# Moving a weight chunk and two band loads forward in the queues of one diffusion step

### What does this kernel compute?

```python
sh1, sc1, gt1, sh2, sc2, gt2 = modulation(c, ada_w[l], ada_b[l])       # silu(c) @ ada_w + ada_b
h = rmsnorm(x, norm1_g[l]) * (1 + sc1) + sh1
p = h @ w_in + b_in                                                    # mq mk mv mo mi mf | cb cc ch | nq nk nv | gates
y_ml = head_rms(mlstm_bidir(mq, mk, mv, ...)) * sigmoid(mo)            # 4 heads x 128
y_cv = cb * short_conv(cc * ch, cv_w)                                  # width 3, 512 channels
y_na = na_latent(nq, nk, nv, ctx_k, ctx_v, rpb)                        # 8 heads x 64, window 8 rows x 16 columns
x += gt1 * ((g0 * (y_ml @ w_pa) + g1 * (y_cv @ w_pb) + g2 * (y_na @ w_pc)) @ w_o)
x += gt2 * expert_choice_ffn(rmsnorm(x, norm2_g[l]) * (1 + sc2) + sh2, ...)   # 16 experts
```

### Which lines change?

The mq chunk of layer 0 is issued as the fourth transfer of weights (after three of `ada_w`) and was the seventh. Its split stands on GpSimd ahead of the five parameter loads and stood behind them. The two first band loads stand ahead of both splits of the cc chunks, and stood between them. The eight cc half units are done in attention steps 2 to 9, and were done in steps 1 to 8; ScalarE empties each of them one step after TensorE made it, as before, the last one behind the loop.

```diff
@@ block.sync
             for n in range(2 * ADA_FIRST):
-                if n == 6:
+                if n == 3:
                     load(0, R_MQ, rows_of(w_in[0, :, :], C_MQ))
@@ block.gpsimd
                 if l == 0:
+                    split(l, R_MQ, 1)
                     pool.wait_ge(ada_head_landed[2 * ADA_FIRST - 1], 16)
                     pool.dma_start(cst[:, K_COS:NCONST], const[:, K_COS:NCONST]).then_inc(params_in.sem, 16)
                 pool.dma_start(par[:, :], prm[l, :, NADA:]).then_inc(params_in.sem, 16)
...
                 if l == 0:
-                    split(l, R_MQ, 1)
                     pool.wait_ge(*h_split.at(l, KD))
                     split(l, R_MQ + 1, 1)
                 split(l, R_G, 1)
...
-                split(l, R_CONV, 1)
                 pool.wait_ge(*nv_stored[0].at(l, 3))
                 pool.wait_ge(*nv_stored[1].at(l, 2))
                 pool.sem_inc(pool_passed, 1)
...
                 band_load(0)
                 band_load(1)
-                split(l, R_CONV + 1, 1)
+                split(l, R_CONV)
                 for n in (2, 3):
                     pool.wait_ge(*att_ps.at(l, n))
                     pool.sem_inc(pool_passed, 1)
                     band_load(n)
@@ block.tensor, attention
                 def conv_piece(s, part):
 
-                    if not 1 <= s <= 2 * KB:
+                    if s < 2:
                         return
-                    i, half = (s - 1) // 2, (s - 1) % 2
+                    i, half = (s - 2) // 2, s % 2
                     if part == 0:
                         if i % 2 == 0 and half == 0:
                             cc_w[:] = split_chunk(l, R_CONV + i // 2)[1:]
-                        if s > 1:
-                            pe.wait_ge(*emptied(l, U_CC + s - 2))
+                        if s > 2:
+                            pe.wait_ge(*emptied(l, U_CC + s - 3))
@@ block.scalar, attention
                     exp(s, 0)
                     exp(s, 1)
-                    if s >= 2:
-                        empty_half(s - 2)
+                    if s >= 3:
+                        empty_half(s - 3)
                     exp(s, 2)
                     copy(s, 0)
                     exp(s, 3)
                     copy(s, 1)
+                empty_half(2 * KB - 1)
```

### What does the profiler show before the change?

How to read it: one execution, slowest core, us unless ns; L and a number is a source line. 1 busy time by engine, 2 the same in 40 slices (tenths; PEclk the granted TensorE clock), 3 DMA queues, 4 the chain that set the end, 5 groups by cost and what they waited for, 6 DMA issues and landing times.

```text
span 3065.2 us, 41344 instructions
## 1 busy us (share of the span) xinstructions
PE 2902.5 (95%) x17186; PEld 2361.0 (77%) x17186; DVE 1787.0 (58%) x2039; ACT 1370.4 (45%) x1759; POOL 544.6 (18%) x215
## 2 busy tenths in 40 slices
PE   3999899999989999999989999999999899999998
PEld 2969888888886666767669698899998667666665
DVE  3651334224427989898976513451242798989797
ACT  2153331111127777776761433301110777777775
POOL 2414223213220000000024143232332100000000
PEclk7989999999999999999999899999999999999999
DMA  8523446466526979897985234422343498989896
GB/s 247 98 28 69 97 93 176 151 169 175 157 84 236 341 275 350 280 343 275 345 267 97 28 69 91 91 47 46 79 83 117 154 347 288 349 276 346 284 336 233
DMA packets 333691, 583.84 MB, mean 190 GB/s; under 512 B 14208, under 2 KB 98176, under 8 KB 333376
## 3 DMA queue, kind: packets, MB, share of 16 engines
q1 hardware_dynamic: 291312, 500.21, 54.7%
q10 hardware_dynamic: 33888, 60.04, 6.0%
q0 software_dynamic: 8304, 20.95, 2.1%
HBM read 567.49 MB, written 9.45 MB: 188 GB/s over the span
## 4 chain that ended last, share of the span: by engine, by line
PE 83%; DMA 6%; DVE 4%; issue 2%; ACT 2%; SPq 1%; POOL 1%; DVEq 1%; POOLq 0%; ACTq 0%
PE ps L862 26%; PE ps L1370 10%; PE ps L1373 10%; PE ps L1378 10%; PE ps L826 6%; PE ps L906 3%; DMA ring<-w_down 2%; DMA arena<-ada_w 2%; PE ps L1287 2%; PE ps L1139 2%; PE ps L1120 1%; DMA arena<-nv_copy 1%; PE ps L1037 1%; PE ps L930 1%; DVE w_lo L2344 1%
## 5 line engine op out<-in xcount | busy, mean ns | idle before, releaser
L2344 DVE TENSOR_TENSOR w_lo<-ring,w_hi 128x2048 fp32r<-128x2048 f32 x256 | 584.1, 2288 | 100.3 <-ACT w_hi L1497 99.5
L1497 ACT ACTIVATE w_hi<-ring 128x2048 fp32r<-128x2048 f32 x256 | 486.4, 1909 | 72.7 <-DMA ring<-w_up 24.1
L862 PE MATMUL ps<-h_hi,w_hi 128*128 128x320 f32 x1632 | 509.6, 312 | 2.6 <-DVE arena L2105 2.0
L862 PE MATMUL ps<-h_lo,w_hi 128*128 128x320 f32 x1632 | 506.5, 310 | 0.0
L862 PE MATMUL ps<-h_hi,w_lo 128*128 128x320 f32 x1632 | 506.5, 310 | 0.0
L698 POOL CAST w_hi<-ring 128x2048 fp32r<-128x2048 f32 (+1 forms) x74 | 141.4, 1911 | 1432.8 <-PE ps L1378 644.5
L700 POOL TENSOR_TENSOR w_lo<-ring,w_hi 128x2048 fp32r<-128x2048 f32 (+1 forms) x74 | 344.9, 4661 | 76.4 <-issue 75.4
L1560 ACT ACTIVATE arena<-ps,par 128x640 f32<-128x640 f32 x80 | 63.4, 795 | 570.4 <-PE ps L862 541.9
L862 PEld LDWEIGHTS ps<-h_hi,w_hi 128*128 128x128 f32 x1632 | 308.5, 189 | 8.9 <-issue 6.1
L2344 DVE TENSOR_TENSOR w_third<-ring,w_third 128x2048 fp32r<-128x2048 f32 x128 | 293.1, 2290 | 34.8 <-ACT w_third L1497 33.8
L862 PEld LDWEIGHTS ps<-h_lo,w_hi 128*128 128x128 f32 x1632 | 308.4, 189 | 0.0
(11 more groups left out here) (334 smaller groups left out, 5490.8 us busy)
## 6 DMA issues: line engine op xcount, KB each, us to landing
ring<-w_gate SPq DMA_DIRECT2D x128, 1024.0 KB, 5.6
ring<-w_up SPq DMA_DIRECT2D x128, 1024.0 KB, 6.1
ring<-w_down SPq DMA_DIRECT2D x128, 1024.0 KB, 6.8
ring<-w_in SPq DMA_DIRECT2D x64, 1024.0 KB, 13.3
arena<-ada_w ACTq DMA_DIRECT2D x40, 1024.0 KB, 7.0
arena<-ada_w SPq DMA_DIRECT2D x8, 1024.0 KB, 16.3
arena<-biasT ACTq DMA_DIRECT2D x16, 512.0 KB, 8.7
ring<-w_o SPq DMA_DIRECT2D x8, 1024.0 KB, 11.7
```

Source lines behind the costliest of these rows:

```text
L862: last = pe.matmul(ps[:, bank(u) + half, 0:HALF], w[:, k, f0:f0 + P], a[:, k, at], start=(k == 0 and part == 0), stop=(k == KD - 1 and par ...
L1497: act.activation(w_his[g % NW], ring[:, ff_slot(l, g), :], ACT.Copy).then_inc(ff_hi_ready.sem, 1)
L2344: dve.tensor_tensor(w_los[g % NW], ring[:, s, :], w_his[g % NW].bitcast(F32), ALU.subtract).then_inc(slot_used[s], 1)
```

### What were the times without the change?

| | |
|---|---|
| Median of 3 runs | 3067.05 us (3057.0 to 3070.22) |
| Profiled execution | 3066.96 us, span 3065.2 us |
| TensorE matmuls, busy | 2902.5 us (95%) |
| VectorE / ScalarE / GpSimd, busy | 1787.0 (58%) / 1370.4 (45%) / 544.6 us (18%) |
| Chain that ended last | PE 83%, DMA 6%, DVE 4%, issue 2%, ACT 2% |
| Granted TensorE clock, 0 to 47 us / 47 to 64 us / 81 to 130 us | 0.87 / 0.50 / 1.00 |
| TensorE busy, 47 to 64 us / 375 to 383 us | 0.20 / 0.64 us |
| DMA from 375 to 383 us | 1.06 of 16 engines busy, 185 GB/s |

### What was expected?

TensorE sets the end, so only its idle stretches pay. Head -15.5 us plus 5 us lost in attention over both layers gave about 3057 us, a gain of 0.3%, range 3045 to 3069.

### Faster or slower?

Faster: a run takes 0.7% less time than it did.

| | before | after |
|---|---|---|
| Median of 6 runs | 3065.47 us (3053.93 to 3070.22) | 3040.37 us (3033.07 to 3049.87) |
| Ratio, 95% interval | | 0.993 (0.9909 to 0.9951) |
| Span of the profiled execution | 3065.2 us | 3042.3 us |
| TensorE matmuls, busy | 2902.5 us | 2907.7 us |

A forecast was written before the change was run, and what follows sets the result against it.

The forecast's parts named there:

- Head: Start of layer 0: the mq chunk, split ahead of the parameter loads, is ready before h; 15.5 us gained.
- First products: Layer 0 head: the 16.68 us of products of the first projection start at about 47 us instead of 63.84.
- second chunk's low half: Layer 0 head: the next mq chunk's subtraction, still behind the parameter loads, ends near 63.6 us at best, when needed.
- The charge of 1 us: Layer 0 head: 1 us lost because the freed slot sends 1 MB more against the parameter loads.
- Drain behind the bands: Attention: the first cc chunk, split behind the band loads, waits for them; its subtraction ends at 380.3 us.
- earlier issue of the bands: Attention, layer 0: bands can be issued once nv is stored, about 358.2 us instead of 362.65.
- Landing of the bands: Attention: without the ring load the bands land an estimated 17.5 us after issue, at 375.7 us.
- the forecast loss of 2.5: Attention: 385.5 against 382.36 us, some 3 us lost; 2.5 per layer with clock effects, 5 in all.
- the split's release of the ring load: Attention: the ring load released by the earlier split is absent while the bands land, estimated at 17.5 us.
- a landing in 12 us: Attention: if the bands land in 12 us, attention gains 2 us per layer and the time is about 3047 us.
- Matmuls moved behind the wait: Attention: 36 matmuls done before the wait now come after it, at most 6 us, about 5 at full pace.
- 1 given back: Attention: a fuller step 9 gives back 1 us of the some 3 us lost.

### Why was the prediction wrong?

The forecast was 3057 us, 3045 to 3069, most likely a change within 0.5%; the kernel takes 3040.4, a gain of 0.7%. The main cause of the outcome is two waits on GpSimd. GpSimd's split of a weight chunk is a cast, a drain (`pool.drain()` in the kernel) and a subtraction, which gives the low half that TensorE needs; behind loads that GpSimd had issued itself, the subtraction started only when they had landed. About two thirds of the gain is the first split of layer 0 (the mq chunk), which no longer stands behind the parameter loads: with this part of the change alone the kernel was 16.5 us faster. The rest is attention, 4.7 us in each layer of this trace (3.0 to 4.7 over three traces with the new order), because the loads of the first two bands no longer share the DMA engines with a 1 MB weight load: the subtraction behind them came 11.2 us after their issue in place of 23.7. The forecast had a gain for the first and a loss for the second.

- **Head, forecast 15.5 us gained: held, with terms that made up for each other.** The trace has 14.4 at the last nv store. First products were expected at 47 us and came at 44.78. The second chunk's low half was expected at 63.6, when TensorE would need it, and came at 63.8, but TensorE was through with the first chunk at 60.5 and waited 3.4 us. The granted clock over the next 5 us (63.9 to 69.0) was 0.67, 1.00 after that, and the 336 matmuls took 51.2 us in place of 49.4. The charge of 1 us for this was too small, the earlier start made up part of it. That the load came fourth instead of seventh played no part that shows: with the load put back to seventh and all else as changed, TensorE reached the second chunk at 63.7 and the last nv store stayed at 340.6.
- **Drain behind the bands, forecast to hold the first cc chunk (the weights of the pieces that TensorE does between attention's products): right in kind.** TensorE's wait moved from the band to the low half of this chunk, 3.4 and 2.4 us. The earlier issue of the bands was also right: 2.95 us after the last nv store (340.70 to 343.65) in place of 7.6.
- **Landing of the bands, estimated at 17.5 us from their issue to the subtraction: the step that failed.** It took 11.2 us, and 6.3 us per layer is nearly all of the 7.2 between the forecast loss of 2.5 and the gain of 4.7. The forecast did see that the split's release of the ring load would come later, but it gave the relief without a working; it named a landing in 12 us as a way to 3047 us. The views to work it out were in the trace of before: while the bands were landing the weight queue had 50.9% of the 16 engines for 23.8 us, 194 engine-us (share times 16 times window); the bands had 77 and the bias tables 83. Without the weights at most 160 were left, 10 us of 16 engines, plus the issue. The table of the profile before hides this: what it calls 1.06 of 16 engines busy is a share of 1.06 of all 16, so they had no time to spare.
- **The cause was shown both ways.** With the ring load held back until the bands had landed, and all else as before, the subtraction came 11.9 us after the issue, attention took 7.5 and 7.0 us less, and the kernel 17 us less. With a ring load put back beside the bands of the changed kernel it came after 18.0 us (19.4 in layer 1), and attention took 8.2 and 8.6 us more. At that landing time the changed order costs 3.5 and 3.9 us per layer against before; the forecast had worked out 2.5 for 17.5 us. So the sum behind the landing comes out about right.
- **Matmuls moved behind the wait, forecast to cost 5 us, with 1 given back: no separate run, and right only in total.** In layer 0 these 36 matmuls take about 6.8 us: twelve stand right behind the wait and take 3.31 us at half the clock, the other 24 come later at 1.76 us per twelve. Against that, the first products of the band, which had run at half the clock behind the longer wait of before, took 1.90 us in place of 3.97. From there to the convolution the 24 extra matmuls added 2.6 us instead of 3.5, so 0.9 was given back, as forecast. That the low clock cost about as much in one place as it gave back in the other is luck.

The Trainium skill, page "DMA: Bandwidth & Descriptors", section "Queues, rings and completion order", says that each DMA engine goes round-robin between the queue rows that have work for it, packet by packet. By that rule a band packet waits for weight packets in between without costing more itself. The traces agree as far as they go, since they do not show the order of the packets: the bands took 74 to 79 engine-us in the kernel before, in the changed one, and in each of the two with the ring load moved, while the subtraction came 11.2 to 23.7 us after their issue.

The bands' place ahead of the splits was not needed for this gain. Holding the ring load in the kernel before did more for attention (7.5 and 7.0 us) than the changed order did (4.7 and 4.7), because there the cc chunk was split already and TensorE waited for nothing. The two were not tried together.

### What carries over to other kernels?

When an instruction is moved ahead of a split, look at what that split releases as well as at what it delays: here the freed ring slot sent 1 MB into the path of the transfer that was waited for. Size a transfer under contention by the engine-us of each queue in its window, not by bytes: take the queue that will be gone out of the sum. And put GpSimd's own loads behind any split with a drain whose result is waited for; the gain of the head is this. Letting another queue issue them was not tried here.

### What did the runs show of the hardware?

- A drain on GpSimd behind DMA loads that it had issued lasted until they had landed: 12.96 us in the head, until 0.5 us after VectorE got the last parameter; 18 to 19 us behind the bands of the kernel before, 6.5 us in the changed one, where the slowest band load landed 21.3 and 8.5 us after its issue. Behind the next cast, with the bands landed, the gap was 0.16 us. That it is the drain itself and not something else in that place was not isolated.
- Two weight loads of the same form, 1040 packets and 1.05 MB, cost 194 engine-us beside the bands in the kernel before and 114 in the changed kernel with a ring load put back, 187 and 109 ns a packet. The source columns differ; why the cost does was not tried.
- In the changed kernel the granted clock was 1.00 from 349 to 356 us in layer 0, with TensorE busy for 6.85 of these 7 us; behind the wait of 3.4 us that follows, it was 0.50 (359.5 to 362.2 us), the 1.2 GHz level, and from 362.6 to 380 it was 1.00. The first 12 matmuls of the cc piece took 3.31 us, and 1.76 us at full clock: behind this short wait 1.5 us more were lost. In the kernel before the clock was also 0.50 behind the wait of 7.4 us for the band (382.4 to 386.0 us), and 2.1 us were lost there.
